# Routing head, out projection and gate copies of a two-layer hybrid MoE trunk on one core, put in another order

**Profile.** How to read it: one execution, slowest core, us unless ns; L and a number is a source line. 1 busy time by engine, 2 the same in 40 slices (tenths; PEclk the granted TensorE clock), 3 DMA queues, 4 the chain that set the end, 5 groups by cost and what they waited for, 6 DMA issues and landing times.

```text
span 1465.4 us, 26296 instructions
## 1 busy us (share of the span) xinstructions
PE 1335.6 (91%) x10835; PEld 867.9 (59%) x10870; DVE 492.4 (34%) x1291; ACT 246.2 (17%) x494; POOL 39.0 (3%) x76
## 2 busy tenths in 40 slices
PE   8997899989897897988999998999899988989888
PEld 6785575656555454554588775765565555545543
DVE  3306543221321232425213644433213212224152
ACT  2211211110111110111132552111101111101011
POOL 1000000001000000000100030000000000000000
PEclk9998899999999999999999998999999999999999
DMA  9741479999999999999873114699999999999950
GB/s 329 273 145 64 163 285 378 386 420 419 412 420 422 422 422 422 422 420 312 245 187 121 51 38 144 260 371 394 421 420 419 420 422 422 422 422 422 420 244 29
DMA packets 98855, 469.98 MB, mean 321 GB/s; under 512 B 24224, under 2 KB 42864, under 8 KB 45904
## 3 DMA queue, kind: packets, MB, share of 16 engines
q1 hardware_dynamic: 95120, 455.18, 78.0%
q0 software_dynamic: 3648, 13.57, 3.0%
HBM read 467.67 MB, written 1.05 MB: 320 GB/s over the span
## 4 chain that ended last, share of the span: by engine, by line
PE 75%; DMA 17%; DVE 4%; issue 1%; ACT 1%; SPq 1%; POOL 0%; DVEq 0%
PE work L1124 18%; DMA ring<-in_exp_w_up 14%; PE work L1157 10%; PE work L1111 8%; PE acc L1175 8%; PE work L800 7%; PE work L809 5%; PE acc L1394 4%; PE acc L835 4%; DMA ring<-in_exp_w_down 3%; PE work L1016 1%; PE work L1085 1%; PE acc L1095 1%; SPq L644 1%; PE work L1045 1%
## 5 line engine op out<-in xcount | busy, mean ns | idle before, releaser
L1124 PE MATMUL work<-ring,z 128*64 128x256 f32 (+1 forms) x4096 | 371.6, 394 | 55.6 <-DMA ring<-in_exp_w_up 45.3
L1124 PEld LDWEIGHTS work<-ring,z 128*64 128x64 f32 (+1 forms) x4096 | 232.5, 129 | 190.5 <-issue 81.2
L1157 PE MATMUL work<-ring,hid 128*64 128x512 f32 (+1 forms) x1024 | 181.6, 595 | 20.1 <-DMA ring<-in_exp_w_down 18.5
L1111 PE MATMUL work<-onehot,bufC 128*128 128x128 bf16 x1664 | 157.8, 226 | 1.9 <-issue 1.9
L1111 PEld LDWEIGHTS work<-onehot,bufC 128*128 128x128 bf16 x1664 | 137.8, 147 | 14.6 <-issue 14.4
L1157 PEld LDWEIGHTS work<-ring,hid 128*64 128x64 f32 (+1 forms) x1024 | 55.5, 125 | 109.4 <-issue 101.0
L1111 PE MATMUL work<-onehot,bufA 128*128 128x128 bf16 x832 | 119.2, 225 | 0.0
L800 PE MATMUL work<-xT,ring 128*128 128x256 f32 x448 | 101.5, 390 | 0.0
L2087 DVE TENSOR_TENSOR silu<-silu,work 128x256 f32<-128x256 f32 x36 | 15.2, 421 | 242.9 <-ACT silu L1560 242.9
L800 PEld LDWEIGHTS work<-xT,ring 128*128 128x128 f32 x448 | 87.9, 197 | 12.3
L1175 PE MATMUL acc<-bufB,hot_T 128*128 128x512 bf16 x272 | 91.7, 380 | 0.1
(11 more groups left out here) (368 smaller groups left out, 1251.1 us busy)
## 6 DMA issues: line engine op xcount, KB each, us to landing
ring<-in_exp_w_gate SPq DMA_DIRECT2D x130, 1024.0 KB, 17.3
ring<-in_exp_w_up SPq DMA_DIRECT2D x130, 1024.0 KB, 19.4
ring<-in_exp_w_down SPq DMA_DIRECT2D x130, 1024.0 KB, 20.4
ring<-in_mlstm_w_in SPq DMA_DIRECT2D x12, 1024.0 KB, 12.2
ring<-in_ple_gate_w SPq DMA_DIRECT2D x8, 1024.0 KB, 21.6
ring<-in_nsa_w_in SPq DMA_DIRECT2D x6, 1024.0 KB, 8.3
ring<-in_mlstm_w_out SPq DMA_DIRECT2D x4, 1024.0 KB, 12.8
ring<-in_nsa_w_in SPq DMA_DIRECT2D x16, 256.0 KB, 5.1
```

The lines of the kernel that those rows point to most:

```text
L1111: ins = mm(dst, x_part[s][:, t, k::KD], onehot[:, hot, t, 0:n_slots], start=(s == 0 and t == 0), stop=(s == 2 and t == NT - 1))
L1124: last = mm(ps[slots, col:col + FF], xg[:, k, slots], wk, start=(k == 0), stop=(k == KD - 1))
L1157: ins = mm(banks[half][b * size:(b + 1) * size, :], turned[:, c:c + size], wk, start=(k == 0), stop=(k == 1))
```

**Timings so far.**

| what | value |
| --- | --- |
| time, median of 3 runs | 1471.61 us (1467.58 to 1474.37) |
| profiled execution, its own time | 1467.24 us, span 1465.4 us |
| PE, DVE, ACT busy over the span | 91%, 34%, 17% |
| 165 to 190 us (layer 0, norm to gather) | PE 19.74 of 25.00 us busy, granted clock 0.80, DMA share 0.46, 155 GB/s |
| 900 to 926 us (layer 1, the same stage) | PE 20.74 of 26.00 us busy, granted clock 0.74, DMA share 0.44, 147 GB/s |
| 190 to 300 us (first experts, layer 0) | PE 109.15 of 110.00 us busy, DMA share 0.90, 367 GB/s |
| 300 to 680 us (later experts, layer 0) | PE 339.08 of 380.00 us busy, DMA share 1.01, 419 GB/s |
| 684 to 705 us (second norm and first gate product) | PE 16.20 of 21.00 us busy, granted clock 0.84 |
| PE waits for in_exp_w_up at L1124 | 45.3 us in 20 waits |
| PE waits for ACT's copy to xT at L1394 | 6.1 us in 2 waits, longest 3.0 us |

**Computes.**

```python
for i in range(2):
    x = layer_norm(ALPHA * x + mixer_i(x))        # mixer ends in an out projection, 1024 x 1024
    x = layer_norm(ALPHA * x + moe_ffn(x, ...))
    x = x + sigmoid(x @ Wg) * (p[i] @ Wp)         # per-layer embedding gate

def moe_ffn(x, ...):                              # 64 experts in 8 groups of 8, FF 256
    scores = sigmoid(x @ router_w)
    biased = scores + router_bias
    grp_score = top_k(biased.reshape(T, 8, 8), 2)[0].sum(-1)
    gmask = the 4 best groups of each token
    _, eidx = top_k(where(gmask, biased, NEG_INF), 8)
    gw = scores[eidx] / scores[eidx].sum() * 2.5
    return routed_experts(x, eidx, gw, ...) + swiglu(x, ws_gate, ws_up, ws_down)
```

**Change tried.** TensorE's out projection runs its column halves one after the other instead of side by side, and VectorE's norm adds the residual and takes statistics by half. Tile 0 of x is turned, copied and multiplied by the router ahead of tile 1's turn; in layer 1 the turn for the mixer and its gate matmuls are ordered likewise. The shared expert's gate weights come by the GpSimd queue into a buffer of their own instead of a ring slot, the product goes to PSUM tile 0, and its second column half is split: four of its eight steps ahead of the first gather, four in stage first. Groups are chosen with a sorted top eight and a replace of the first four, instead of a pairwise comparison. VectorE takes tile 0's low part later. Before the embedding gate, ScalarE copies tile 0 ahead of tile 1's square root, and the product's first half starts after the first copy. The diff, cut to its core:

```diff
-    before = ["pT"] + [("xT", g) for g in range(4)] + ["logits", "sh_gate", "rank", "xgL", "xgH", "by_rank"]
+    before = [("xT", 0), ("xT", 1), "pT", "logits", ("xT", 2), ("xT", 3), "rank", "xgL", "xgH", "by_rank"]
...
@@ pool (DMA issues)
+                wait_full(pool, (0, ("num", MH - 1)) if layer == 0 else (1, ("O", NPAIR - 1, NT - 1)))
+                pool.dma_start(sh_gate_w, a["sh_w_gate"][layer].rearrange("(p k) n -> p (k n)", k=KD)).then_inc(sem("ld_sh_gate"), 16)
...
@@ TensorE, out_projection
-                    for j in range(4):
-                        w = piece(PIECE_OUT[layer] + j).rearrange("p (k c) -> p k c", k=2)
-                        for i in range(2):
-                            for half in range(2):
+                    for half in range(2):
+                        for j in range(4):
+                            w = piece(PIECE_OUT[layer] + j).rearrange("p (k c) -> p k c", k=2)
+                            for i in range(2):
                                 last = mm(acc[:, t, half * 512:(half + 1) * 512], mixT[:, 2 * j + i, t * P:(t + 1) * P],
                                           w[:, i, half * 512:(half + 1) * 512], start=(j == 0 and i == 0), stop=(j == 3 and i == 1))
-                        if t == NT - 1:
-                            last.then_inc(rows_used, 1)
-                        elif j == 3:
-                            last.then_inc(sem("out_tile0"), 1)
+                            if (t, half) == (NT - 1, 1):
+                                last.then_inc(rows_used, 1)
+                            elif j == 3:
+                                last.then_inc(sem("out_half"), 1)
...
@@ TensorE, nsa
+                for t in range(NT):
+                    transposes_of(1, "x1T", x[:], (sem("ple_done"), t + 1), t)
+                    if t == 0:
+                        ps = wait_free(pe, (1, "g"))
                     wait_tile(1, "x1T", t)
...
@@ TensorE, tail
+                def sh_gate(c, ks):
+
+                    w = sh_gate_w.rearrange("p (k c) -> p k c", k=KD)
+                    for k in ks:
+                        last = mm(acc[:, 0, c * T:(c + 1) * T], w[:, k, c::2], xT[:, k, :], start=(k == 0), stop=(k == KD - 1))
+                    return last
+
+                def logits(t):
+
+                    wait_tile(layer, "xT", t)
+                    ps = wait_free(pe, (layer, "logits"))
+                    for k in range(KD):
+                        last = mm(ps[:, t * NE:(t + 1) * NE], xT[:, k, t * P:(t + 1) * P], router[:, k, :], start=(k == 0), stop=(k == KD - 1))
+                    return last
+
+                transposes_of(layer, "xT", x[:], (sem("ln_done"), NT * 2 * layer + 1), 0)
                 pe.wait_ge(sem("ld_p"), 16 * (layer + 1))
                 ps = wait_free(pe, (layer, "pT"))
                 for k in range(2):
@@ -1036,16 +1054,13 @@
                         c = (k * NT + t) * P
                         last = nc.tensor.transpose(ps[:, c:c + P], p_in[:, t, k::2], ident)
                 full(last, (layer, "pT"))
-                transposes(layer, "xT", x[:], [(sem("ln_done"), NT * 2 * layer + t + 1) for t in range(NT)])
                 pe.wait_ge(sem("ld_router"), 32 * (layer + 1))
-                ps = wait_free(pe, (layer, "logits"))
-                for t in range(NT):
-                    wait_tile(layer, "xT", t)
-                    for k in range(KD):
-                        last = mm(ps[:, t * NE:(t + 1) * NE], xT[:, k, t * P:(t + 1) * P], router[:, k, :], start=(k == 0), stop=(k == KD - 1))
-                full(last, (layer, "logits"))
-
-                proj_T(layer, "sh_gate", PIECE_SH[layer], True)
+                logits(0)
+                transposes_of(layer, "xT", x[:], (sem("ln_done"), NT * 2 * layer + 2), 1)
+                full(logits(1), (layer, "logits"))
+                pe.wait_ge(sem("ld_sh_gate"), 16 * (layer + 1))
+                pe.wait_ge(sem("acc_read"), 2 * layer + 1)
+                sh_gate(0, range(KD))
...
+                sh_gate(1, range(4))
                 pe.wait_ge(sem("x_low"), NT * (layer + 1))
                 pe.wait_ge(sem("hot_ready"), layer * UNITS + 1)
...
@@ TensorE, run_stage
                     if name == "first":
+                        sh_gate(1, range(4, KD)).then_inc(sem("sh_full"), 1)
                         turn_tables(st)
...
-                        pe.wait_ge(sem("acc_read"), 2 * layer + 1)
+                        pe.wait_ge(sem("sh_silu"), layer + 1)
...
@@ TensorE, gate_product
+                        if q == 0 and j % 2 == 0:
+                            pe.wait_ge(sem("xT2_read_act"), 3 * layer + 1 + j // 2)
...
                 turn_x(0)
-                pe.wait_ge(sem("xT2_read_act"), 3 * layer + 2)
                 gate_product(0)
                 turn_x(1)
                 gate_product(1)
...
@@ ScalarE, norm
                         high_part(n // 2, 0)
                         mid_part(n // 2, 0)
+                        copy_T(n // 2, "xT", xT, 0)
+                        copy_T(n // 2, "xT", xT, 1)
+                    elif t == 0:
+                        copy_x(n // 2 - 1, 0)
+                        copy_x(n // 2 - 1, 1)
...
@@ ScalarE, tail
-                copies_T(layer, "xT", xT)
-
+                high_part(layer, 1)
+                copy_T(layer, "xT", xT, 3)
                 mid_part(layer, 1)
                 ps = wait_full(act, (layer, "logits"))
                 free(af(score[:].rearrange("p t e -> p (t e)"), ps[:, 0:NT * NE], ACT.Sigmoid), (layer, "logits"))
-                ps = wait_full(act, (layer, "sh_gate"))
-                free(af(silu[:, 1, :], ps[:, :], ACT.Silu), (layer, "sh_gate"))
...
@@ ScalarE, run_stage
+                        act.wait_ge(sem("sh_full"), layer + 1)
+                        af(silu[:, 1, :], acc[:, 0, 0:512], ACT.Silu).then_inc(sem("sh_silu"), 1)
...
@@ VectorE, norm
-                    if k == 0 and t == 0:
-                        dve.wait_ge(sem("out_tile0"), layer + 1)
-                    elif k == 0:
-                        dve.wait_ge(rows_used, ROWS_BEFORE_LOOP[layer])
-                    else:
-                        dve.wait_ge(sem("over_done"), NT * layer + t + 1)
-                    step(stt(z[:, t, :], x[:, t, :], ALPHA, acc[:, t, :], ALU.mult, ALU.add), sem("acc_read") if t == NT - 1 else None)
                     for half in range(2):
-                        last = nc.vector.bn_stats(lnst[:, t, half, :], z[:, t, half * 512:(half + 1) * 512])
+                        c = slice(half * 512, (half + 1) * 512)
+                        if k == 0 and (t, half) == (NT - 1, 1):
+                            dve.wait_ge(rows_used, ROWS_BEFORE_LOOP[layer])
+                        elif k == 0:
+                            dve.wait_ge(sem("out_half"), 3 * layer + 2 * t + half + 1)
+                        elif half == 0:
+                            dve.wait_ge(sem("over_done"), NT * layer + t + 1)
+                        step(stt(z[:, t, c], x[:, t, c], ALPHA, acc[:, t, c], ALU.mult, ALU.add), sem("acc_read") if (t, half) == (NT - 1, 1) else None)
+                        last = nc.vector.bn_stats(lnst[:, t, half, :], z[:, t, c])
...
@@ VectorE, choose
-                g3 = grp[:].rearrange("p (t g) -> p t g", t=NT)
-                for t in range(NT):
-                    other = g3[:, t, :].unsqueeze(1).to_broadcast([P, NEG, NEG])
-                    own = g3[:, t, :].unsqueeze(2).to_broadcast([P, NEG, NEG])
-                    tt(gcmp[:, t], other, own, ALU.is_gt)
-                    last = tt(geq[:, t], other, own, ALU.is_equal)
+                g3, m3 = [v[:].rearrange("p (t g) -> p t g", t=NT) for v in (grp, marked)]
+                for t in range(NT):
+                    last = nc.vector.max(top8[:, t, :], g3[:, t, :])
                 step(last)
-                for t in range(NT):
-                    last = tt(geq[:, t], geq[:, t], cst("before").rearrange("p (a b) -> p a b", a=NEG), ALU.mult)
+                step(copy(top_grp[:, :, 0:TOPG], top8[:, :, 0:TOPG]))
+                for t in range(NT):
+                    last = nc.vector.match_replace(m3[:, t, :], top_grp[:, t, :], g3[:, t, :], 3e38)
                 step(last)
-                step(tt(gcmp[:], gcmp[:], geq[:], ALU.add))
-                step(nc.vector.reduce_sum(rank[:], gcmp[:].rearrange("p t a b -> p (t a) b"), axis=AX.X))
-
-                step(ts(grp[:], rank[:], float(TOPG) - 0.5, None, ALU.is_lt))
-                e3 = [v[:].rearrange("p t (g e) -> p (t g) e", g=NEG) for v in (biased, cand)]
-                step(ts(rank[:], grp[:], BIG, -BIG, ALU.mult, ALU.add))
-                step(tt(e3[0], e3[0], grp[:].unsqueeze(2).to_broadcast([P, NT * NEG, 8]), ALU.mult))
-                step(tt(e3[0], e3[0], rank[:].unsqueeze(2).to_broadcast([P, NT * NEG, 8]), ALU.add))
+                step(stt(marked[:], marked[:], -BIG, grp[:], ALU.add, ALU.subtract))
```

(49 more changed lines are left out.)

**Estimate beforehand.** It took TensorE's serial path to set the gather's start and DMA to bound later experts. 4 us a layer ahead of the experts and 3 behind, two times 7, gave 14 us: 1457.5 us predicted, range 1450 to 1466.

**After the run.** New time over old: 0.9899, so faster.

The changed kernel takes 1455.69 us (median of 5, 1453.68 to 1458.7) against 1468.51 us (1467.58 to 1474.37, now five runs of the kernel before instead of three). The medians differ by 12.8 us; the ratio is 0.9899, 95% interval 0.9878 to 0.9919, which is 14.8 us. The profiled execution took 1457.05 us with a span of 1455.2 us, 10.2 us shorter than the span before.

What follows compares the result with a forecast made beforehand.

Steps and rivals of the forecast that it cites:

- Embedding gate, forecast 3 us a layer: Behind the experts: gate product starts after one copy, about 2.9 us earlier; taken as 3 us a layer.
- Norm by halves, forecast 1.2 us: Routing head: half of the add and one statistics step, about 1.2 us, leave tile 1's norm.
- Choice, forecast 1.4 us less: VectorE's choice before the gather: 5.8 us shrinks by 1.4 us, staying just under the half gate product.
- Logits of tile 0 in idle time, 2.8 us with the norm: Routing head: half of 6.72 us moves into TensorE's idle time; with the shorter norm, logits ready 2.8 us earlier.
- Half of the shared expert's gate product leaves the stretch before the ranks: Routing head: 4.2 us leaves; 2.1 us comes back before the gather, 2.1 us in stage first.
- Clock, forecast up to 1 us a layer: Routing head: removed idle time may hold the granted clock, 0.80, higher, worth up to 1 us.
- The experts' stream moves with the gather: Later experts: DMA restarts when first-body slots free; gather about 5 us earlier, first bodies 3 us earlier.
- The strongest way to the other side: Experts' DMA slots free no sooner and ScalarE lengthens the norm; only part of the tail's gain left, 1468 us.
- Mixer's turn neutral: Start of layer 1's mixer: the new order of the turn neither gains nor loses time.

**Why the prediction was right in its time, and where its reasons were off.**

The kernel got 12.8 us faster by the medians (1468.51 to 1455.69) and 14.8 us by the ratio (0.9899); the forecast was 14 us, to 1457.5 us. The main cause is at the embedding gate: its first product follows ScalarE's first early copy instead of a 3 us wait, so it starts 2.6 us earlier and, at full clock, takes about 2.4 us less, in each of the two layers. These copies alone, put into the kernel before, gave 8.8 us. The rest comes from the routing head, the stretch from the out projection to the experts. There the changed order puts matmuls that the clock slows where others wait for VectorE anyway; this part is read from traces, as the times don't resolve it.

- **Embedding gate, forecast 3 us a layer: start right, size off.** The forecast moved only the start, by 2.9 us. The product started 2.6 us earlier, behind one copy, and also shrank from 9.54 to 7.13 us; the granted clock in its first 3 us was 0.50 before and 1.00 after. The stretch is 5.0 us shorter in layer 0 and 4.9 in layer 1. With these copies alone in the kernel before the time fell by 8.8 us, and with them taken out of the changed kernel it rose by 8.5 us, with the wait (3.23 us) and the long product (9.76 us) back. This is the greater part of the gain, and is shown from both sides. The early copies don't secure the clock: in 2 of 14 such stretches the product still took 8.83 us.
- **Norm by halves, forecast 1.2 us: right.** With whole tiles put back the gather came 1.3 us later in layer 0, at the same low clock.
- **Choice, forecast 1.4 us less: right** (5.81 to 4.45 us). Its worth in time was not tried alone. That it stays just under the time of half the shared gate product did not follow from the forecast's own numbers (4.4 against 4.2 us). It held where the clock was low (the half product took 5.45 us); at full clock it took 3.68 and TensorE waited 2.46 us for the choice.
- **Logits of tile 0 in idle time, 2.8 us with the norm: right only at low clock.** They do run in the norm. At low clock, both with the gate product whole, the second product of the first experts, behind which all the moved work is done, started 37.2 us behind the out projection without this order and 34.8 with it: 2.4 us for the order alone. At full clock, with the logits put behind tile 1's turn, the gather stood at 16.7 us in both layers, as early as with the change, because all the logits take 3.68 us there and VectorE's choice then bounds the head. The forecast had taken their price, 6.72 us, from a stretch at half clock.
- **Half of the shared expert's gate product leaves the stretch before the ranks: neutral behind the gather, as forecast, at low clock only.** The forecast took 4.2 us out and put 2.1 us back before the gather and 2.1 us in stage first, so it is no gain in the sum but for the earlier gather. With the whole product put back ahead of the ranks the kernel took 1454.62 us, no longer than the changed one. At low clock the second expert product then started 0.6 to 0.7 us later; at full clock, with the logits behind the turn in both kernels, the whole product was 1.1 us better (32.3 against 33.4 us).
- **Clock, forecast up to 1 us a layer: the mis-sized term.** At the embedding gate it is 2.4 us a layer, for which the forecast had nothing. In the head, from the out projection to the experts' second product, the old order took 38.3 to 39.7 us at low clock (both layers of the kernel before and of that with the gate copies alone). With both orders put back into the changed kernel it took 37.2 us where the clock fell and 32.3 where it didn't. The changed order took 34.1 and 33.5 us. So a fall of the clock costs the old order 4.9 us and the new one 0.7, and at full clock the new one is 1.2 us slower. The forecast hoped that the clock would be held up; it isn't: with the changed head it fell in four of six stretches seen (three kernels that share that head). What changed is that the slowed matmuls are no longer all on the path.
- **The experts' stream moves with the gather: right.** The second product came 4.2 and 6.3 us earlier, the end of the experts 4.1 and 5.5 us, through some 380 us in which DMA is busy at 417 GB/s. In all nine traces the time from that product to the end of the experts was 482.8 to 483.2 us in layer 0 and 480.7 to 481.8 in layer 1, whenever the product started. The strongest way to the other side, slots that come free no sooner, didn't happen.
- **Mixer's turn neutral: missed.** The first projection starts 0.8 us later with the new order, and about 3 us later where the clock falls in its two waits; to the projections' end the changed kernel's trace took 67.5 us and that of the kernel before 62.5. By the times, putting the turn back was not told from the changed kernel (ratios 0.9912 and 0.9899 with overlapping intervals).

That the time came out within 2 us of the forecast is in part luck. In the traces the gate copies gave 4 us more than forecast over both layers and the head 1 to 2 us more, and the mixer took 8.7 us back, of which 3.3 us are most likely no effect of the change. Open are the worth of the shorter choice by itself, and why the kernel with the logits put behind the turn has a median 4 us above the changed one: its one trace shows no longer head, at full clock, and the estimate of 2.4 us a layer at low clock would account for it, but no trace of its slower executions exists.

**What to carry to other kernels.**

Before pricing a row that is to be moved, look at the granted clock of its window: 32 logit matmuls cost 6.72 us in one and 3.68 in another. Where a wait stands ahead of a long TensorE stretch on the path, look at the stretch too: here a wait of 3 us, shortened by copying a half as soon as it is turned, gave 2.6 us in the start and 2.4 us in the product. Where the wait can't be removed, put work that others don't wait for right behind it; here that cut the cost of a fall from 4.9 to 0.7 us, and cost 1.2 us where the clock stayed up. Don't judge such an order from one trace.

**What the runs showed of the hardware that was not expected.**

- The fall of the clock is not fixed by the program. After an idle stretch of 3.21 us, ahead of the same 64 matmuls, it fell to 0.50 for about 10 us in layer 0 and stayed at 1.00 in layer 1 of one execution; after a wait of 0.82 us ahead of matmuls of 32 columns in layer 1's mixer it fell in eight of nine traces with the same code there, and not in the ninth. The Trainium skill says in "TensorE: Matmul & The Clock Gate", Part 1, that the activity window is "free-running" and isn't reset when a kernel starts. The falls seen here are consistent with that; no run here shows the window itself.
- Waits of 0.5 to 0.8 us can precede a fall: in layer 0 of the changed kernel's head the waits were 0.47, 0.72 and 0.72 us and the clock was 0.50 from 173 to 176 us. In layer 1 they were 0.44, 0.76 and 0.72 us and it stayed at 1.00.
- An experts' stretch in which DMA is nearly always busy (share 0.90 to 1.01) passes a shift of its start on nearly whole: in layer 0 the shift of 4.2 us at the second expert product was 4.1 us at the experts' end, some 480 us later; in layer 1 6.3 us were 5.5.
